# A state-space recurrence moved from GpSimd to VectorE, longer scans, another bank for the query latents, and moved loads

## What was changed

`sum_in` and the low parts of `cq0` go from GpSimd to VectorE. A table `mags` holds a chunk's four magnitudes, each repeated along its segment with a zero ahead of it, and `scan` runs over four segments at once. The query latents are written to bank 6, and TensorE waits for the last eviction only ahead of `g0`. Page units 1, 0, 2, 3 are loaded behind `cq1`, `g2`, `g4` and `a0`. GpSimd's phase tables and output weights wait for the block's last low part. At the start the first weight tile comes in two halves, and SyncE issues the constants and tiles 2 and 3 at once.

```diff
-UNIT_AT = ("q1", "g4", "g5", "a1")
+UNIT_AT = {"cq1": 1, "g2": 0, "g4": 2, "a0": 3}
...
-        load(raw[:, 0, 0:FIRST, :], first[:, 0:FIRST, :], S.raw_first)
         load(gains[:, :], a["gains"], S.gains_in)
-        load(raw[:, 0, FIRST:KC, :], first[:, FIRST:KC, :], S.raw_in0)
+        load(raw[:, 0, 0:4, :], first[:, 0:4, :], S.raw_first)
+        load(raw[:, 0, 4:8, :], first[:, 4:8, :], S.raw_in0)
         slot(1, a["w_gu1"][1], WCH)
+        load(ones[:, :], a["ones"], S.ones_in)
         load(lane[:, :], a["lane"], S.ones_in)
-        load(ones[:, :], a["ones"], S.ones_in)
-        sp.wait_ge(S.x_in3, 16)
         slot(2, a["w_gu1"][2], WCH)
-        sp.wait_ge(S.x_in4, 16)
         slot(3, a["w_gu1"][3], WCH)
+        for dst, src in ((ident, "ident"), (ropesum, "ropesum"), (groupsum, "groupsum"), (trig, "trig")):
+            load(dst[:, :], a[src], S.consts_in)
+        load(s5p[:, 0:3, :], a["s5par"], S.s5_in)
...
             if PIECES[i] in UNIT_AT:
-                v = UNIT_AT.index(PIECES[i])
+                v = UNIT_AT[PIECES[i]]
+                if v == 1:
+                    sp.wait_ge(S.x_pe, UC)
                 if v == 0:
                     sp.wait_ge(S.bwd_done, UC)
                 if v == 2:
                     sp.wait_ge(S.y_pe, UC)
+                if v == 3:
                     sp.wait_ge(S.kvn_done, LC)
...
+        def magnitudes(c):
+
+            act.wait_ge(*((S.rot_done, c) if c else (S.mags_done, 1)))
+            nc.scalar.copy(mags[:, :, 1:SEG], s5p[:, MAG4, 4 * c:4 * c + 4].rearrange("p (j o) -> p j o", o=1).to_broadcast([P, 4, SEG - 1])).then_inc(S.mags_done, 1)
...
+            if b in (1, 2):
+                pool.wait_ge(S.hidl_last, b + 1)
...
-        sum_in(0)
-        sum_in(1)
-        sum_in(2)
         add_squares(N_KV, LC)
-        w = piece_width("cq0") // HALVES
-        for x in range(HALVES):
-            pool.wait_ge(S.own_hi, x + 1)
-            nc.gpsimd.tensor_tensor(p_lo[PLACE[x]][:, 0:w], ring[RING_SLOT[0]][:, x * w:(x + 1) * w],
-                                    p_hi[PLACE[x]][:, 0:w].bitcast(FP), ALU.subtract).then_inc(S.own_lo, 1)
-        sum_in(3)
...
+        def sum_in(c):
+
+            dve.wait_ge(S.fwd_done, c + 1)
+            nc.vector.tensor_tensor(s_rot[:, 0], s_fwd[:, 0], s_fwd[:, 1], ALU.add)
+            nc.vector.tensor_tensor(s_rot[:, 1], s_fwd[:, 2], s_fwd[:, 3], ALU.subtract).then_inc(S.in_done, 1)
+
         def scan(c):
+
             dve.wait_ge(S.in_done, c + 1)
-            for j in range(4):
-                mag = s5p[:, MAG4, 4 * c + j:4 * c + j + 1].to_broadcast([P, SEG])
-                for x in range(2):
-                    ins = nc.vector.tensor_tensor_scan(s_rot[:, x, j], mag, s_rot[:, x, j], 0.0, ALU.mult, ALU.add)
+            dve.wait_ge(S.mags_done, c + 2)
+            for x in range(2):
+                line = s_rot[:, x].rearrange("p j n -> p (j n)")
+                ins = nc.vector.tensor_tensor_scan(line, mags[:, :, :].rearrange("p j n -> p (j n)"), line, 0.0, ALU.mult, ALU.add)
             ins.then_inc(S.rot_done, 1)
...
         scan(2)
         backward(2)
+        lo("cq0")
         sum_out(2)
         forward(3)
+        sum_in(3)
         tile_out("r")
...
-        pe.wait_ge(S.evac, S_END)
+        pe.wait_ge(S.evac, S_END - 1)
         pe.wait_ge(S.xo_done, 2)
         for i in range(2):
-            projected("cq%d" % i, bank(4)[0:T, 0:Q_LORA], xo_hi, xo_lo, 4 * i, KC)
+            projected("cq%d" % i, bank(6)[0:T, 0:Q_LORA], xo_hi, xo_lo, 4 * i, KC)
...
         def gate_piece(n, of=range(HALVES)):
-            if n == 2:
+            if n == 0:
+                pe.wait_ge(S.evac, S_END)
+            if n == 4:
                 pe.wait_ge(S.cqn_done, 1)
```

More of the change, by code:

```diff
@@ L56 @@
 NRAW = 4
-FIRST = 2
 ROUND = 1.5 * 2.0 ** 23
@@ L200, in build @@
     sel = new("sel", [HT])
+    mags = new("mags", [4, SEG])
     h_at = region(KC * T4)
@@ L351, in build @@
                  f_sil f_hid f_t f_hh f_hl down_done h3_done h3_sq sum3_done root3 y_gain y_done
-                 hp_new trig_done dve_own pool_own""".split())
+                 hp_new mags_done trig_done dve_own pool_own""".split())
     sem = {n: nc.alloc_semaphore(n) for n in sem_names}
@@ L373, in _ @@
         first = a["w_gu1"][0].rearrange("p (c n) -> p c n", n=P)
-        load(raw[:, 0, 0:FIRST, :], first[:, 0:FIRST, :], S.raw_first)
         load(gains[:, :], a["gains"], S.gains_in)
-        load(raw[:, 0, FIRST:KC, :], first[:, FIRST:KC, :], S.raw_in0)
+        load(raw[:, 0, 0:4, :], first[:, 0:4, :], S.raw_first)
+        load(raw[:, 0, 4:8, :], first[:, 4:8, :], S.raw_in0)
         slot(1, a["w_gu1"][1], WCH)
+        load(ones[:, :], a["ones"], S.ones_in)
         load(lane[:, :], a["lane"], S.ones_in)
-        load(ones[:, :], a["ones"], S.ones_in)
-        sp.wait_ge(S.x_in3, 16)
         slot(2, a["w_gu1"][2], WCH)
-        sp.wait_ge(S.x_in4, 16)
         slot(3, a["w_gu1"][3], WCH)
+        for dst, src in ((ident, "ident"), (ropesum, "ropesum"), (groupsum, "groupsum"), (trig, "trig")):
+            load(dst[:, :], a[src], S.consts_in)
+        load(s5p[:, 0:3, :], a["s5par"], S.s5_in)
+        load(c_pow[:, 0, 0], a["cre"], S.s5_in)
+        load(c_pow[:, 0, 1], a["cim"], S.s5_in)
+        load(b_in[:, :, :, :], a["b_in"], S.s5_in)
+        load(pages[:, :], a["pages"], S.pages_in)
+        load(rope_pages[:, :], a["rope_pages"], S.pages_in)
+        load(n_h0[:, :, :], a["h0"], S.h0_in)
+        load(newmask[0:HT, :], a["newmask"], S.mask_in)
         def keep(s):
@@ L395, in keep @@
                 t += 2 * nb + KC
[L397 to L416, removed]
         s, g, c = 0, 0, 0
@@ L423, in _ @@
                 keep(s)
-                constants(s)
                 s, g = s + 1, g + 1
@@ L548, in _ @@
                 act.wait_ge(S.raw_first, 16)
-                nc.scalar.copy(w_hi[:, 0, 0:FIRST, :], raw[:, 0, 0:FIRST, :]).then_inc(S.hi_first, 1)
-            if k == FIRST - 1:
+                nc.scalar.copy(w_hi[:, 0, 0:4, :], raw[:, 0, 0:4, :]).then_inc(S.hi_first, 1)
+            if k == 2:
                 act.wait_ge(S.raw_in0, 16)
-                nc.scalar.copy(w_hi[:, 0, FIRST:KC, :], raw[:, 0, FIRST:KC, :]).then_inc(S.hi_done, 1)
+                nc.scalar.copy(w_hi[:, 0, 4:8, :], raw[:, 0, 4:8, :]).then_inc(S.hi_done, 1)
         split_hi(1)
@@ L593, in _ @@
                 split_hi(t + 2, t + 1)
+            if i == 0:
+                act.wait_ge(S.s5_dve, 4)
+                magnitudes(0)
             if m == "u0":
@@ L609, in _ @@
                 ins.then_inc(S.lay_done, 1)
+                if c == 2:
+                    magnitudes(1)
             if m[0] == "v":
@@ L612, in _ @@
                 square(N_KV, int(m[1]), ckv[:, int(m[1]), :])
+                if m == "v0":
+                    magnitudes(2)
         def hi(name):
@@ L633, in _ @@
         hi("cq0")
+        magnitudes(3)
         hi("cq1")
@@ L638, in _ @@
         act.wait_ge(S.own_inv, 1)
-        nc.scalar.activation(cqn[0:T, :], bank(4)[0:T, 0:Q_LORA], ACT.Square, scale=own_rms[0:T, 1:2], accum_out=own_rms[0:T, 3:4]).then_inc(S.cq_sq, 1)
+        nc.scalar.activation(cqn[0:T, :], bank(6)[0:T, 0:Q_LORA], ACT.Square, scale=own_rms[0:T, 1:2], accum_out=own_rms[0:T, 3:4]).then_inc(S.cq_sq, 1)
         act.wait_ge(S.cq_sq, 1)
@@ L861, in _ @@
         nc.gpsimd.memset(silu[:, 0, 0:1], 1.0).then_inc(S.root_cell, 1)
+        nc.gpsimd.memset(mags[:, :, 0:1], 0.0).then_inc(S.mags_done, 1)
         f, t = 0, 0
@@ L890, in _ @@
                 add_squares(N_MIX, KC)
[L892 to L898, removed]
         pool.wait_ge(S.kept1, 16 * (FILLS // 2))
@@ L1065, in _ @@
             if k == 0:
-                first_lo(0, FIRST, S.hi_first, S.lo_first)
-            if k == FIRST - 1:
-                first_lo(FIRST, KC, S.hi_done, S.lo_done)
+                first_lo(0, 4, S.hi_first, S.lo_first)
+            if k == 2:
+                first_lo(4, 8, S.hi_done, S.lo_done)
         split_lo(1)
@@ L1126, in forward @@
             dve.wait_ge(S.x_pe, c + 1)
-            if c >= 1:
-                dve.wait_ge(S.in_done, c)
             j = slice(4 * c, 4 * c + 4)
@@ L1190, in _, with lo @@
         nc.vector.tensor_scalar(own_rms[:, 8:8 + UC], gains[:, BGLU:BGLU + UC], 0.5, None, ALU.mult).then_inc(S.half_bias, 1)
+        def lo(name, of=range(HALVES)):
+            i, w = RI[name], piece_width(name) // HALVES
+            for x in of:
+                k = HALVES * SI[name] + x
+                dve.wait_ge(S.own_hi, k + 1)
+                nc.vector.tensor_tensor(p_lo[PLACE[k]][:, 0:w], ring[RING_SLOT[i]][:, x * w:(x + 1) * w],
+                                        p_hi[PLACE[k]][:, 0:w].bitcast(FP), ALU.subtract).then_inc(S.own_lo, 1)
         tile_out("u0")
@@ L1195, in _ @@
         forward(0)
+        sum_in(0)
         split_lo(S_MIX + 4)
@@ L1201, in _ @@
         forward(1)
+        sum_in(1)
         split_lo(S_MIX + 5)
@@ L1207, in _ @@
```

(7 more changed lines are left out.)

## The computation

```python
h = h + 0.5 * _swiglu(_rms(h, g_ffn1), w_ffn1_gate, w_ffn1_up, w_ffn1_down)
proj = _rms(h, g_mix) @ w_in          # a_in, c_q, c_kv, k_r, g_a, g_b
...
# S5 branch: 32 groups x 64 complex states over 512 tokens
h_re, h_im = lax.associative_scan(_cplx_combine, (a_re, a_im, x_re, x_im), axis=1)
y = einsum(h_re, c_re) - einsum(h_im, c_im) + d_skip * a_in
y_a = (gelu(y) * sigmoid(gelu(y) @ w_glu + b_glu)) @ w_a_out
...
# latent attention: queries from rms(c_q), keys and values from rms(c_kv) and the pages
q_lat = einsum(q_nope, w_uk)
y_b = einsum(softmax(q_lat @ ckv + q_rope @ krope) @ ckv, w_uv) @ w_b_out
merged = sigmoid(g_a) * y_a + sigmoid(g_b) * y_b
h = h + merged @ w_out
h = h + 0.5 * _swiglu(_rms(h, g_ffn2), w_ffn2_gate, w_ffn2_up, w_ffn2_down)
```

## Where the time went without the edit

| | before |
|---|---|
| median of 3 runs | 711.04 us |
| profiled execution, its own time | 713.8 us |
| its span (core 0, the slowest; others from 701.0) | 711.7 us |
| TensorE busy | 659.6 us (93%) |
| VectorE busy | 404.7 us (57%) |
| ScalarE busy | 292.8 us (41%) |
| GpSimd busy | 213.3 us (30%) |
| TensorE's first matmul begins | 9.04 us |
| `x` to `h`, 520 KB each: issue to landing | 13.1 us |
| DMA, 450 to 462 us | 1 GB/s |
| DMA, 500 to 530 us | 323 GB/s |

### One profiled run, no edit

One profiled execution on the slowest core, in us unless ns is written; L12 is line 12 of the kernel. 1 busy time (PEld: TensorE's weight loads), 2 busy tenths in 40 slices (PEclk: granted clock), 3 DMA queues, 4 the chain that ended last, 5 costly groups with the idle time before them and its releaser, 6 DMA issues. The chain is left out here.

```text
span 711.7 us, 12175 instructions; the slowest of 8 cores (701.0 to 711.7 us)
## 1 busy us (share of the span) xinstructions
PE 659.6 (93%) x5134; PEld 571.1 (80%) x5134; DVE 404.7 (57%) x573; ACT 292.8 (41%) x438; POOL 213.3 (30%) x249
## 2 busy tenths in 40 slices
PE   3999999999989999999999999858969989899996
PEld 3999999999989999999999999835854456455553
DVE  3833366233388533265334686797535358887886
ACT  4532242323212223211232658434432346877775
POOL 0022119964792355895111322550000000000000
PEclk9999999999999999999999999979969999999999
DMA  7453233278853399533311532069998059999991
GB/s 197 140 181 96 69 97 119 89 221 272 263 163 117 93 243 251 141 104 94 115 45 45 139 108 82 1 238 303 338 306 255 1 148 332 330 341 336 340 338 53
DMA packets 29917, 127.13 MB, mean 179 GB/s; under 512 B 5020, under 2 KB 5660, under 8 KB 22888
## 3 DMA queue, kind: packets, MB, share of 16 engines
q1 hardware_dynamic: 26312, 115.31, 52.2%
q0 software_dynamic: 2816, 8.92, 4.8%
q10 hardware_dynamic: 736, 2.15, 1.1%
HBM read 117.05 MB, written 9.30 MB: 178 GB/s over the span
## 5 line engine op out<-in xcount | busy, mean ns | idle before, releaser
L950 DVE TENSOR_TENSOR w_lo<-raw,w_hi 128x1024 fp32r<-128x1024 f32 (+2 forms) x81 | 94.9, 1172 | 174.6 <-ACT w_hi L506 166.3
L1436 PE MATMUL d<-x_hi,w_hi 128*128 128x260 f32 x784 | 160.3, 286 | 12.4 <-DVE w_lo L1061 9.0
L1436 PE MATMUL d<-x_hi,w_lo 128*128 128x260 f32 x784 | 159.2, 285 | 0.4 <-issue 0.4
L1436 PE MATMUL d<-x_lo,w_hi 128*128 128x260 f32 x784 | 159.0, 285 | 0.0
L506 ACT CAST w_hi<-raw 128x1024 fp32r<-128x1024 f32 (+2 forms) x82 | 76.9, 938 | 153.5 <-PE d L1436 151.2
L1223 DVE TENSOR_TENSOR p_lo<-ring,p_hi 128x1024 fp32r<-128x1024 f32 (+1 forms) x100 | 119.3, 1233 | 34.8 <-ACT p_hi L626 34.6
L1436 PEld LDWEIGHTS d<-x_hi,w_hi 128*128 128x128 f32 x784 | 122.2, 190 | 13.4 <-DVE w_lo L1061 11.1
L626 ACT CAST p_hi<-ring 128x1024 fp32r<-128x1024 f32 (+1 forms) x102 | 101.0, 1038 | 56.9 <-PE d L1573 18.3
L1436 PEld LDWEIGHTS d<-x_hi,w_lo 128*128 128x128 f32 x784 | 122.0, 190 | 0.8 <-issue 0.8
L1436 PEld LDWEIGHTS d<-x_lo,w_hi 128*128 128x128 f32 x784 | 122.0, 190 | 0.0
L1436 PE MATMUL d<-hid_hi,w_hi 128*128 128x260 f32 x352 | 72.7, 288 | 3.4 <-DVE w_lo L950 2.8
(11 more groups left out here) (349 smaller groups left out, 907.3 us busy)
## 6 DMA issues: line engine op xcount, KB each, us to landing
ring<-w_gu SPq DMA_DIRECT2D x22, 1024.0 KB, 18.3
raw<-w_gu SPq DMA_DIRECT2D x43, 512.0 KB
ring<-w_d SPq DMA_DIRECT2D x11, 1024.0 KB, 18.0
raw<-w_d SPq DMA_DIRECT2D x24, 384.0 KB
kv_here<-stage SPq DMA_DIRECT2D x16, 512.0 KB, 4.3
ring<-w_g SPq DMA_DIRECT2D x8, 1024.0 KB, 11.0
kv<-kv_here SPq DMA_DIRECT2D x4, 2048.0 KB, 19.7
ring<-w_o SPq DMA_DIRECT2D x4, 1024.0 KB, 12.0
```

The source lines that it names most:

```text
L950: nc.vector.tensor_tensor(w_lo[:, s % 2, 0:n, :], raw[:, s % NRAW, 0:n, :], w_hi[:, s % 2, 0:n, :].bitcast(FP), ALU.subtract).then_inc(S.l ...
L1436: ins = mm(out[:, b, :], w[:, pos, k, :], x[:, k, b * HALF:(b + 1) * HALF], start=k == 0 and x is xh and w is w_hi, stop=k == nk - 1 and w ...
```

## Measured

Change in run time: -0.79%.

The changed kernel takes 706.84 us (median of 5 runs, 705.84 to 707.53) beside 712.18 us of the kernel before (5 runs). The ratio is 0.9921, with a 95% interval of 0.9907 to 0.9935: by it 5.6 us are won, under 1%. Five executions in which cores ran at a lower clock and some per cent longer (two of the kernel before, one of the third experiment and two of the fourth) are left out of all ratios. The profiled execution's slowest core, core 2, has a span of 705.0 us, against 711.7 us.

The account below looks back on a forecast made before the run. TensorE bounds up to the mixer, then engines wait for one another, and the last 130 us are a weight stream. TensorE's waits of 16.0 us, less 4 and 1, gave 11 us: 700 us, range 693 to 709.

Parts of the forecast that it names:

- VectorE was late in the recurrence: Recurrence: TensorE's waits of 8.4 us for the rotary key's eviction and 2.8 us for rotated inputs would go.
- VectorE's new work: Recurrence: VectorE takes on sums and low parts, of which 4 us stay ahead of TensorE's first query matmul.
- One of these now goes out while the queue is empty, so this wait should close.: Key weights: one 2 MB page load goes out early, so TensorE's 4.8 us wait for them closes.
- The start: Kernel start: constants and two weight tiles now compete with the inputs, costing 1 us.
- the gain is kept to the end: Last weight stream: it begins when the page attention has released its buffers, so what is won earlier is kept.

Follow-up runs that it names:

- the third experiment: The kernel before with only the page units' new places (behind cq1, g2, g4, a0): 711.44 us, ratio 0.9973.
- the fourth: The changed kernel with page unit 1 early behind cq1 but units 0, 2 and 3 in the places of the kernel before: 701.18 us (middle run), ratio 0.984.

## Review

### Why the prediction was half right, and where it failed

The forecast was 700 us, 11 us less than before; 5.6 us came.

**Right: VectorE was late in the recurrence, and this costs TensorE's time.** The forecast put 8.4 us of TensorE's waits (for the rotary key's eviction) and 2.8 us (for rotated inputs) down to it and took 4 us off for VectorE's new work, which leaves 7.2 us. With the new recurrence and all page loads left in their old places, the kernel took 706.93 us, 5.8 us less than before. Counted on each core from VectorE's reciprocal of the mixer's norm, TensorE's first query product begins 42.7 us on instead of 52.0, so 9.3 us earlier. Part of it is given back right behind, again to VectorE: on the slowest core TensorE waits 1.45 us ahead of a column sum and 1.66 us for the low parts of the second query tile. The wait for the rotary key's eviction (8.4 us) is gone, the one for rotated inputs fell from 2.8 to 0.5 us, and the worst chunk's scans went from 6.89 to 3.40 us. How much of this is due to the sums on VectorE, to the longer scans and to the other bank was not separated.

**Wrong: "One of these now goes out while the queue is empty, so this wait should close."** The forecast took the 4.8 us that TensorE waits for the key weights as won, because one of the 2 MB page loads ahead of them now goes out early. That page unit 1 goes out early is true, and the wait for the key weights did close (4.8 us before, none after). The step that failed is to count the 4.8 us as won: it looked at this one unit and overlooked the two that moved with it. Unit 0 went ahead of the gate weights `g3`, and unit 2 ahead of the `glu` weights and the gate weights `g5`, which TensorE needs sooner than any page. So the 2 MB that unit 1 left free ahead of `g5` were filled again by unit 2: from `g0` to `g5` the queue holds the same bytes as before, 8.75 MB of weights and masks and two units. On the slowest core the DMA engines were busy 91% or more in each stretch of four to six microseconds from 460 to 512 us, but for 81% from 472 to 478 us. `g5` took 21.55 us from issue to landing, and ScalarE and VectorE stood still some 10 us for it. Counted from the mixer's reciprocal, `g5` could be cast after 88.9 to 94.6 us, where it had been 92.0 to 92.6 us before: some 3 us sooner at best, and on the slowest core 2 us later. With unit 2 behind it, it was cast after 81.4 to 84.1 us. TensorE now stood still for `g3`, `glu` and `g5`, 6.5 us in all on the slowest core, where it had stood still 4.8 us for the key weights. The wait had only changed its owner.

**The main cause of the smaller gain is therefore the order of the page loads**, and the runs show it from both sides. With unit 2 alone put back behind `g5`, the kernel took 702.96 us, 9.4 us less than before. With units 0, 2 and 3 all in their old places and unit 1 alone sent early, it took 701.18 us (middle of three runs; 11.4 us less by the ratio): the gain that was forecast for the change. The change's load order by itself, on the old recurrence, saved 1.9 us, and on top of the new recurrence nothing that can be measured (0.9921 with it and 0.9918 without). Sending unit 1 early is of use, though: with the old order throughout, TensorE still waited 4.7 us for the key weights, and sending unit 1 alone early was worth 5.6 us more. So both terms could be had at about their forecast size, 5.8 us for the recurrence (7.2 forecast, less 1 for the start) and 5.6 us for the key weights (4.8 forecast), but the load order of the change gave back the second.

**Also not seen: the cores no longer meet at `g5`.** It is cast 92.0 to 92.6 us after the mixer's reciprocal on every core before, and 88.9 to 94.6 us after. ScalarE waits for it on every core in both kernels, 1.1 to 4.6 us before and 8.7 to 10.7 us after. Why the DMA is slower on some cores was not tried. This spread is not what the gain was lost to: the median core's span fell as much as the longest one's, by 6.3 us (706.4 to 700.2) and 6.5 us (710.9 to 704.4), means of twelve runs of the kernel before and five of the change.

**The start** was taken as 1 us lost, and no run shows this term. On the slowest core of each profile the first matmul begins at 8.23 us instead of 9.04, and `x` lands in 12.5 us instead of 13.1. The mixer's reciprocal begins, in the median of the cores, at 417.0 to 418.1 us in the four kernels with the new start and at 416.0 and 418.4 us in the two with the old one, and the cores of one kernel differ by some 5 us there. So neither a loss nor a gain can be read from it; the start was not run by itself.

**That the gain is kept to the end held.** The first wait for `gu` weights behind the page attention is 23.19 us, as before (23.47), only earlier, at 575.34 instead of 580.00 us (slowest core of each).

For the contention of the two engines the Trainium skill has a rule (SBUF — State Buffer, section "Who interferes with whom"): a VectorE instruction with two inputs in SBUF contends with a GpSimd one that reads SBUF. The traces agree as to the slowing: before, a chunk's scans took 2.63 us with GpSimd quiet and 6.89 us beside its sum and low parts, and after, 2.33 us with GpSimd quiet and 3.40 us beside a sum of 1.42 us.

For the queue the Trainium skill states (DMA: Bandwidth & Descriptors, section "Queues, rings and completion order") that the descriptors of one issuing engine are consumed in the order of its ring on each DMA engine. The trace agrees: a 1 MB weight behind page units on SyncE's queue landed after 21.55 us, while the DMA engines were 96% busy or more in each stretch of four to six microseconds from 478 to 512 us.

### What to carry to other kernels

When a prefetch is moved forward, write down for each weight that an engine waits for how many bytes lie ahead of it in its queue, before and after, for all loads that moved and not only for the one that was moved on purpose. A load that is needed late belongs behind every load that is needed sooner, or into a stretch in which the queue is empty: here the one load that went into such a stretch was worth 5.6 us, and the order of the others took that back. And when the rows of one core stand for all, compare a point of the trace on all cores, before and after, and their spans over several runs: here one weight tile was cast within 0.6 us on all cores before, and within 5.7 us after.

### What the runs showed of the hardware

**A wait costs more than its length.** In the change TensorE stands still for `glu` and again for `g5`, 2.26 and 2.17 us on the slowest core, and the granted clock falls beside them. The stretches of core 2 of the change (us; busy time of TensorE, its weight loads, VectorE, ScalarE, GpSimd; granted clock, DMA share, GB/s):

```profile
500.00:506.00 6.00, 3.74 (x22) 2.35 (x20) 2.38 (x6) 0.62 (x1) 0.00 (x0) 1.00 0.97 324
506.00:518.00 12.00, 9.83 (x41) 8.06 (x42) 3.65 (x5) 4.83 (x9) 0.00 (x0) 0.52 1.01 287
```

and of core 5 of the kernel with unit 1 alone moved:

```profile
500.00:506.00 6.00, 6.00 (x44) 4.93 (x43) 4.42 (x9) 2.85 (x4) 0.00 (x0) 1.00 1.01 309
506.00:518.00 12.00, 10.43 (x79) 8.86 (x77) 5.37 (x7) 4.86 (x11) 0.00 (x0) 0.92 1.01 322
```

After 2.26 us of idleness ahead of the `glu` product the clock of 506 to 518 us is 0.52, so mostly the lower of its two levels (1.2 and 2.4 GHz), and the 512-column products of `g5` follow each other every 0.43 us instead of every 0.23 us. The matmuls of the two stretches are not the same ones, but single products can be compared. The 32 matmuls with the `glu` weights take 6.46 us on that core of the change, and without a wait ahead of them 3.68 us. The 32 matmuls with the key weights take 7.09 us behind a wait of 4.84 us in the kernel before, and 3.85 us without one (core 5 with unit 1 alone moved):

```profile
505.86 3.68 PE L1659 MATMUL d<-z,ring 128*128 128x68 f32 x32
...
512.58 3.85 PE L1670 MATMUL e<-q,ring 64*128 64x68 f32 x32
```

```profile
522.13 7.09 PE L1673 MATMUL e<-q,ring 64*128 64x68 f32 x32 [4.84 <-DMA ring<-w_ukt]
```

So a wait that is taken out of a sum by its length alone, as the 4.8 us for the key weights were, is priced too low where the clock falls beside it: here by some 3 us of slower matmuls. That all of this reaches the kernel's end is not shown.

**Longer scans saved little.** Eight scans of 128 elements took 2.63 us, two of 512 took 2.33 us, for the same 1,024 elements and with GpSimd quiet; the magnitudes came from one repeated value before and from a table after. This is 0.3 us a chunk. The worst chunk lost 3.5 us as the GpSimd work beside it went from some 5 us to 1.42 us; the scans' length alone was not run.
